# Mixers of a two-block network: forgetting rows, running sums, mask and attention scores as a rounded part and a remainder; short convolutions on another engine

### What does this kernel compute?

```python
a_cs = jnp.cumsum(a, axis=-1)                     # running sums of dt*A in a chunk
l_mat = jnp.exp(segsum(a))
cb = jnp.einsum("bclgn,bcsgn->bgcls", cm, bm)
y_diag = jnp.einsum("bgcls,bgecls,bcsgep->bclgep", cb, l_mat, xdt)
...
cum_f = jnp.transpose(jnp.cumsum(log_f, axis=1), (0, 2, 1))
for i in range(seq // Q_BLOCK):                   # Q_BLOCK 128, seq 512
    s = jnp.einsum("bqhd,bkhd->bhqk", q[:, q0:end], k[:, :end]).astype(jnp.float32) * scale
    s = s + cum_f[:, :, q0:end, None] - cum_f[:, :, None, :end]
    prob = jax.nn.softmax(jnp.where(mask, s, -jnp.inf), axis=-1)
    outs.append(jnp.einsum("bhqk,bkhd->bqhd", prob.astype(v.dtype), v[:, :end]))
...
yg = yg * lax.rsqrt(jnp.mean(jnp.square(yg), axis=-1, keepdims=True) + RMS_EPS)
...
return bg * causal_depthwise_conv(cg * xin, conv_w)      # three taps
```

### Which lines change?

The query and key tiles of the attention are rounded on ScalarE and their remainders taken on VectorE, and the scores become three fp32r passes. The forgetting rows are kept as a rounded row and a remainder row (rows 0 and 32 onwards of a tile that is zero elsewhere), added by one fp32r matmul with a selecting matrix over 128 rows in place of an f32 one over 4 rows; the mask is one fp32r matmul. The running sums of the scan are computed once for all heads by four f32 matmuls, split in the same way, and spread over the partitions by fp32r matmuls. GpSimd prepares the tables and runs the short convolutions, each tap as a multiplication and an addition. On VectorE the inverse roots, the normalisation, the splits of the result and one split of the output weights are placed behind the softmax steps of the same step or in a later one. The diff, without the semaphores and the loop bodies that only call the new functions:

```diff
@@ -378,8 +378,11 @@
         logf = place("logf", [P, 4, FOX_H], F32, after("a_row"))
         a_head = place("a_head", [P, SSD_H], F32, after("logf"))
         cacc = place("cacc", [P, 4, SEQ], F32, used["raw"][0] + 2 * 4 * SLOT)
-        grow = place("grow", [P, 10 * P], F32, after("cacc"))
-        assert after("grow") <= used["w_hi"][0]
+        grow = place("grow", [P, 10 * P], F32R, after("cacc"))
+        crow = place("crow", [P, SEQ], F32R, after("grow"))
+        fqk_hi = place("fqk_hi", [P, 4, SEQ], F32R, used["cacc"][0])
+        fqk_lo = place("fqk_lo", [P, 4, SEQ], F32R, used["proj"][0] + 4 * SEQ * FQ)
+        assert after("crow") <= used["w_hi"][0]
         s_names = ["lmat", "emat", "mmat", "cdec"]
         ss = {n: place(f"ss_{n}", [P, 4, P], F32, ctx0 + 2048 * i) for i, n in enumerate(s_names)}
         xdt = place("xdt", [P, 4, SSD_P], F32, after("ss_cdec"))
@@ -390,7 +393,11 @@
         decs = place("decs", [P, 2, 4, SSD_H], F32, after("csum"))
         fprob = place("fprob", [P, 2, SEQ], F32, after("decs"))
         fprobT = place("fprobT", [P, 2, 4, P], F32, after("fprob"))
-        assert after("fprobT") <= A
+        ident_r = place("ident_r", [P, P], F32R, after("fprobT"))
+        negmask_r = place("negmask_r", [P, P], F32R, after("ident_r"))
+        heads_r = place("heads_r", [P, SSD_H], F32R, after("negmask_r"))
+        assert after("heads_r") <= A
+        sc_t = place("sc_t", [P, 2, SEQ], F32, used["xrow"][0])
         y_hi = place("y_hi", [P, 4, SEQ], F32R, used["proj"][0] + 4 * SEQ * Z)
         y_lo = place("y_lo", [P, 4, SEQ], F32R, used["ss_mmat"][0])
         assert after("y_lo") == used["state"][1] and used["y_hi"][0] >= used["sq_a_lat"][1]
...
@@ -1122,6 +1139,32 @@
                     eng.wait_ge(r_sw, j + 2)
                     eng.tensor_tensor(x, x, mcos[:, 0, :], ALU.mult).then_inc(r_cos, 1)
 
+            def mixer_tables(mx):
+
+                eng.wait_ge(s_ada, mx.x.asum)
+                for t in (grow, crow):
+                    eng.memset(t[:, :].bitcast(F32), 0.0).then_inc(m_tab, 1)
+                eng.tensor_scalar(ident_r[:, :], ident[:, :], 1.0, None, ALU.mult).then_inc(m_tab, 1)
+                eng.tensor_scalar(negmask_r[:, :], negmask[:, :], 1.0, None, ALU.mult).then_inc(m_tab, 1)
+                eng.tensor_tensor(heads_r[:, :], ident[:, 0:SSD_H], ident[:, LO:LO + SSD_H], ALU.add).then_inc(m_tab, 1)
+
+            def short_convs(mx):
+
+                l, lp = mx.l, mx.p
+                for t in range(2):
+                    b = NSC * l + 3 * t
+                    eng.wait_ge(s_evac, lp.e0 + XIN - NX + t + 1)
+                    for k in range(3):
+                        acc, tap = proj[:, XIN + t, :], pc(f"sconv_w_{l}", 3 * t + 2 - k)
+                        if k == 0:
+                            eng.tensor_scalar(acc, proj[:, CG + t, :], tap, None, ALU.mult).then_inc(m_sc, 1)
+                            eng.wait_ge(m_mul, 40 * (l + 1))
+                            continue
+                        eng.tensor_scalar(sc_t[:, k - 1, 0:SEQ - k], proj[:, CG + t, 0:SEQ - k], tap, None, ALU.mult)                           .then_inc(m_sct, 1)
+                        eng.wait_ge(m_sct, 4 * l + 2 * t + k)
+                        eng.wait_ge(m_sc, b + k)
+                        eng.tensor_tensor(acc[:, k:], acc[:, k:], sc_t[:, k - 1, 0:SEQ - k], ALU.add).then_inc(m_sc, 1)
+
             def attention(kind):
                 a = ATT[kind]
 
...
@@ -1526,6 +1573,17 @@
                     eng.wait_ge(m_g, 4 * M + i + 1)
                     eng.activation(grow[0:FOX_H, GOFF[i]:GOFF[i] + n], ps[0:FOX_H, 5, 0:n], ACT.Copy).then_inc(m_gc, 1)
 
+                def running_sums():
+
+                    eng.wait_ge(m_tab, N_MT * (M + 1))
+                    eng.wait_ge(m_cr, M + 1)
+                    eng.activation(crow[0:SSD_H, :], ps[0:SSD_H, 2, :], ACT.Copy).then_inc(m_crh, 1)
+
+                def fox_operand(j):
+
+                    eng.wait_ge(s_evac, lp.e0 + j + 1)
+                    eng.activation(fqk_hi[:, j, :], proj[:, FQ + j, :], ACT.Copy).then_inc(m_fqh, 1)
+
                 def ssd_exp(it):
 
                     i = 8 * M + it
...
@@ -1599,8 +1660,8 @@
                             eng.wait_ge(m_ms, 2 * M + g + 1)
                             eng.activation(ss[("lmat", "emat")[g]][:, :, :].rearrange("p a t -> p (a t)"), ps[:, 2 + g, :],
                                            ACT.Sqrt, scale=1.0 / 256, bias=eps_t[:, 1:2]).then_inc(m_sd, 1)
-                    if x == S_RMS + 2:
-                        for t in range(4):
+                    if x in (S_RMS + 2, S_RMS + 3):
+                        for t in range(2 * (x - S_RMS - 2), 2 * (x - S_RMS - 1)):
                             rounded(t)
                 eng.wait_ge(s_tile, lp.t0 + NTILE)
                 for t in range(4, DC):
@@ -2205,6 +2266,10 @@
                         mm = eng.matmul(ps[:, 3, 2 * P + 32 * i:2 * P + 32 * (i + 1)], m, a, start=True, stop=True,
                                         skip_group_check=True)
                     mm.then_inc(m_cs, 1)
+                    for c in range(4):
+                        mm = eng.matmul(ps[0:SSD_H, 2, c * P:(c + 1) * P], a_row[:, c, :], tri[:, :], start=True, stop=True,
+                                        skip_group_check=True)
+                    mm.then_inc(m_cr, 1)
 
                 def transposes(c):
 
@@ -2224,7 +2289,7 @@
                     if i == 0:
                         eng.wait_ge(m_sp, NSP * (M + 1))
                     else:
-                        eng.wait_ge(m_gc, 4 * M + i)
+                        eng.wait_ge(m_gl, 4 * M + i)
                     for b in range(i - 1, -1, -1):
                         eng.matmul(ps[0:FOX_H, 5, 0:(b + 1) * P], logf[:, b, :],
                                    past[:, 3 - b:4, :].rearrange("p a t -> p (a t)"), start=(b == i - 1), stop=(b == 0),
@@ -2238,13 +2303,16 @@
                     cs = slice(c * P, (c + 1) * P)
                     if it == 0:
                         eng.wait_ge(m_csx, 2 * (M + 1))
+                        eng.wait_ge(m_tab, N_MT * (M + 1))
+                        eng.wait_ge(m_crl, M + 1)
                     if i:
                         eng.wait_ge(m_sexp, 2 * i)
                         eng.wait_ge(m_diff, 2 * i)
                         eng.wait_ge(m_mul, 5 * i)
                     for h in range(4):
-                        eng.matmul(ps[:, 2, h * P:(h + 1) * P], a_row[:, c, 4 * g + h:4 * g + h + 1].broadcast_to([P, P]),
-                                   tri[:, :], start=True, stop=True)
+                        eng.matmul(ps[:, 2, h * P:(h + 1) * P],
+                                   heads_r[:, 4 * g + h:4 * g + h + 1].broadcast_to([P, P]),
+                                   crow[:, cs], start=True, stop=True)
                     eng.matmul(ps[:, 3, 0:P], proj[:, XBC + 4 + g, cs], proj[:, XBC + 6 + g, cs], start=True, stop=True)\
                        .then_inc(m_pre, 1)
 
@@ -2274,15 +2342,17 @@
                     F, (h, i) = 16 * M + f, divmod(f, 4)
                     n, hp = (i + 1) * P, slice((h % 2) * HD, (h % 2 + 1) * HD)
                     if f == 0:
-                        eng.wait_ge(s_evac, lp.e0 + 4)
-                        eng.wait_ge(m_gc, 4 * (M + 1))
+                        eng.wait_ge(m_fql, 4 * (M + 1))
+                        eng.wait_ge(m_gl, 4 * (M + 1))
+                        eng.wait_ge(m_tab, N_MT * (M + 1))
                     if F:
                         eng.wait_ge(m_fp, F)
-                    eng.matmul(ps[:, 5, 0:n], proj[hp, FQ + h // 2, i * P:n], proj[hp, FK + h // 2, 0:n], start=True,
-                               stop=False, skip_group_check=True)
-                    eng.matmul(ps[:, 5, 0:n], ident[0:FOX_H, h:h + 1].broadcast_to([FOX_H, P]),
-                               grow[0:FOX_H, GOFF[i]:GOFF[i] + n], start=False, stop=False, skip_group_check=True)
-                    eng.matmul(ps[:, 5, i * P:n], ident[:, :], negmask[:, :], start=False, stop=True,
+                    q, k = h // 2, 2 + h // 2
+                    passes(ps[:, 5, 0:n], fqk_hi[hp, q, i * P:n], fqk_lo[hp, q, i * P:n], fqk_hi[hp, k, 0:n],
+                           fqk_lo[hp, k, 0:n], True, False)
+                    eng.matmul(ps[:, 5, 0:n], heads_r[:, h:h + 1].broadcast_to([P, P]),
+                               grow[:, GOFF[i]:GOFF[i] + n], start=False, stop=False, skip_group_check=True)
+                    eng.matmul(ps[:, 5, i * P:n], ident_r[:, :], negmask_r[:, :], start=False, stop=True,
                                skip_group_check=True).then_inc(m_fs, 1)
 
                 def fox_turn(f):
@@ -3264,19 +3334,24 @@
                         a = eng.tensor_tensor(proj[:, NX + j, :], src, proj[:, XIN + j - (BG - NX), :], ALU.mult)
                     a.then_inc(s_evac, 1)
 
-                def short_conv(t):
-
-                    b = NSC * M + 3 * t
```

(94 more changed lines are left out.)

### Where does the old version spend its time?

The page is one execution under the profiler, slowest core; times in us unless marked ns, Lnnn a source line. Parts: engine busy times, 40 slices in busy tenths (PEclk is TensorE's granted clock), DMA queues, the critical chain, the costliest instruction groups (busy, mean ns, idle before and its releaser), DMA issues.

```text
span 4064.5 us, 51538 instructions
## 1 busy us (share of the span) xinstructions
PE 3881.5 (95%) x20314; PEld 3248.1 (80%) x20314; DVE 2538.2 (62%) x4089; ACT 1380.8 (34%) x1984; POOL 531.5 (13%) x529
## 2 busy tenths in 40 slices
PE   8999999999999999999999999889999989999998
PEld 6888876888888887778887678778888877888886
DVE  4666666754675667668545479776666366866335
ACT  2212333322232224333223158632211234863223
POOL 1000400300120012011003300050000051103001
PEclk7999999999999999999999989989999999999999
DMA  4554211344343432124332001113323102222221
GB/s 170 200 193 169 89 63 52 119 167 157 128 157 144 166 122 76 42 83 156 135 104 78 32 20 32 64 52 125 125 101 128 56 29 80 64 82 74 100 96 62
DMA packets 71229, 415.97 MB, mean 102 GB/s; under 512 B 8928, under 2 KB 12128, under 8 KB 30048
## 3 DMA queue, kind: packets, MB, share of 16 engines
q1 hardware_dynamic: 69744, 406.63, 28.5%
q10 hardware_dynamic: 1264, 6.29, 0.4%
HBM read 391.92 MB, written 2.10 MB: 97 GB/s over the span
## 4 chain that ended last, share of the span: by engine, by line
PE 78%; DVE 15%; issue 3%; ACT 2%; POOL 2%; DMA 1%; DVEq 0%; SPq 0%; ACTq 0%; POOLq 0%
PE ps L1866 23%; PE ps L1868 22%; PE ps L1867 22%; DVE nmax L3628 2%; DVE w_lo L2674 1%; PE ps L1860 1%; POOL sq_h_lat L1032 1%; PE ps L2568 1%; DVE gp_lo L3645 1%; DVE rstd_lat L2989 1%; DVE x_lat L3000 1%; DVE ada_acc L2760 1%; ACT w_hi L1208 1%; DVE x_lat L3011 1%; PE ps L2106 1%
## 5 line engine op out<-in xcount | busy, mean ns | idle before, releaser
L1866 PE MATMUL ps<-h_hi,w_lo 128*128 128x512 f32 (+2 forms) x2872 | 1100.7, 383 | 75.5 <-DVE h_lo L3019 50.6
L1868 PE MATMUL ps<-h_hi,w_hi 128*128 128x512 f32 (+2 forms) x2872 | 1075.5, 374 | 0.0
L1867 PE MATMUL ps<-h_lo,w_hi 128*128 128x512 f32 (+1 forms) x2800 | 1049.3, 375 | 0.0
L2674 DVE TENSOR_TENSOR w_lo<-raw,w_hi 128x2048 fp32r<-128x2048 f32 (+3 forms) x262 | 562.4, 2147 | 608.0 <-ACT w_hi L1208 607.4
L1208 ACT ACTIVATE w_hi<-raw 128x2048 fp32r<-128x2048 f32 (+3 forms) x262 | 457.8, 1748 | 1364.0 <-PE ps L1868 1164.1
L1866 PEld LDWEIGHTS ps<-h_hi,w_lo 128*128 128x128 f32 (+1 forms) x2872 | 550.2, 192 | 184.9 <-DVE h_lo L3019 40.8
L1868 PEld LDWEIGHTS ps<-h_hi,w_hi 128*128 128x128 f32 (+1 forms) x2872 | 550.3, 192 | 96.7
L1867 PEld LDWEIGHTS ps<-h_lo,w_hi 128*128 128x128 f32 x2800 | 537.4, 192 | 87.9 <-issue 0.5
L1866 PE MATMUL ps<-hid_hi,w_lo 128*128 128x512 f32 (+1 forms) x1272 | 501.6, 394 | 14.3 <-DVE w_lo L2674 6.6
L2760 DVE SCALAR_TENSOR_TENSOR ada_acc<-raw,c_act,ada_acc 128x256 f32<-128x256 f32 x1141 | 499.9, 482 | 16.8
L1868 PE MATMUL ps<-hid_hi,w_hi 128*128 128x512 f32 (+1 forms) x1272 | 491.8, 387 | 0.0
(11 more groups left out here) (469 smaller groups left out, 5959.3 us busy)
## 6 DMA issues: line engine op xcount, KB each, us to landing
raw<-ada SPq DMA_DIRECT2D x114, 1024.0 KB, 4.9
raw<-ffn_in SPq DMA_DIRECT2D x87, 1024.0 KB, 6.7
raw<-mlp_in SPq DMA_DIRECT2D x32, 1024.0 KB, 4.9
raw<-mlp_out SPq DMA_DIRECT2D x32, 1024.0 KB, 5.1
raw<-ffn_out SPq DMA_DIRECT2D x32, 768.0 KB, 4.5
raw<-ffn_out SPq DMA_DIRECT2D x32, 640.0 KB, 3.9
raw<-mix_p SPq DMA_DIRECT2D x14, 1024.0 KB, 4.9
raw<-mix_x SPq DMA_DIRECT2D x8, 1024.0 KB, 4.8
```

Source lines behind the costliest of these rows:

```text
L1866: eng.matmul(out, lo_w, hi_x, start=first, stop=False, skip_group_check=True)
L1867: eng.matmul(out, hi_w, lo_x, start=False, stop=False, skip_group_check=True)
L1868: return eng.matmul(out, hi_w, hi_x, start=False, stop=last, skip_group_check=True)
L2674: eng.tensor_tensor(w_lo[:, slot, 0:ln.width], raw[:, slot, 0:ln.width], w_hi[:, slot, 0:ln.width].bitcast(F32), ALU.subtract).then_inc(s_ ...
```

### How long did it take before?

| what | value |
|---|---|
| time, median of three runs | 4062.2 us (4057.88 to 4062.54) |
| profiled execution: time, span | 4066.21 us, 4064.5 us |
| PE / DVE / ACT / POOL busy, share of the span | 95% / 62% / 34% / 13% |
| chain of work that ended last, by engine | PE 78%, DVE 15%, issue 3%, ACT 2%, POOL 2% |
| first mixer, 565 to 655 us: PE, DVE, ACT, POOL busy | 89.96, 56.66, 34.21, 0.00 us of 90; granted clock 1.00 |
| first mixer, 655 to 690 us: PE, DVE, ACT, POOL busy | 30.39, 23.96, 8.82, 0.00 us of 35; granted clock 0.85 |
| second mixer, 1636 to 1726 us: PE, DVE busy | 89.97, 57.55 us of 90; granted clock 1.00 |
| second mixer, 1726 to 1762 us: PE, DVE busy | 31.41, 23.96 us of 36; granted clock 0.86 |

### What did the forecast say?

TensorE was taken to bound both mixers; scores 10, scan 3.5 less 0.9 for running sums, and end of mixer 7 make 19.6 us per mixer, 39 us for two: 4023 us. Predicted 4025 us, range 4008 to 4046.

### Faster or slower?

Run time went down by 1.0%.

The kernel after took 4017.97 us (median of 4 runs, 4016.48 to 4024.75), the kernel before 4061.8 us beside it (4 runs, 4057.88 to 4062.54). The ratio is 0.9897, 95% interval 0.988 to 0.9914: 44 us less by the medians. The profiled execution of after took 4024.75 us with a span of 4023.0 us, 41.5 us under the span of before.

A forecast was written before the change was run, and what follows sets the result against it.

The forecast's parts named there:

- The score products: Attention scores on TensorE: rounded forms spare about 1.0 us at 512 columns, 0.2 at 128, 10 us per mixer.
- The 0.1 us extra forecast for each of the three passes: Query-key scores at 512 columns: three rounded passes take 0.7 us plus perhaps 0.1 each, about even with f32's 1.05.
- The reason given, that operands with few rows don't load behind the running matmul: Query-key score passes: operands with few rows seem not to load behind the running matmul, perhaps 0.1 us extra per pass.
- The scan: A scan group's four f32 matmuls should halve: 8 x 0.45 = 3.5 us per mixer, less 0.9 for new running sums.
- The end of the mixer: Inverse root behind the softmax: waits of 1 and 2 us, most of the clock kept, 7 us spared per mixer.
- The reason given for that term: End of the mixer: the 3.34 us inverse root ahead of a block's maximum makes TensorE wait 3.92 us, then lowers its clock.
- The short convolutions: About 7 us each on idle GpSimd, with three steps to spare.
- The rival in which short, narrow rounded passes cost more than f32: Such passes cost more; softmax makes TensorE wait every step, dropping its clock: about 4085 us; slower by over 0.2%: 0.04.

### Why was the prediction right, and which terms were off?

The forecast was 4025 us, range 4008 to 4046; 4018 us were measured. The main cause is that the small matmuls between the large passes got cheaper on TensorE, which was busy 89.96 of 90 us in the steady part of a mixer at full clock: 1.29 us for a 512-column block of scores in place of 2.34, and 0.40 us for the four matmuls that spread the scan's running sums in place of 0.89. The second cause is that VectorE's work around the last softmax blocks stops TensorE less: 2.5 us of waits per mixer in place of 4.6, and no time at 1.2 GHz behind them in place of about 10 us. Both mixers together take 299.8 us in place of 341.1 us from the dt transposes to the output projection. With the scores alone put back to f32 the two took 318.4 us and the kernel 4036 us; with the whole new placement of VectorE's work alone, and nothing else of the change, the two took 327.3 us and the kernel 4050 us.

- The score products. The forecast was 10 us per mixer: about even for queries and keys, 0.8 us spared on a 512-column forgetting row, 0.1 on the mask. By the starts of the matmuls it is 11.6 us: 1.05, 0.87, 0.67 and 0.32 us for 512, 384, 256 and 128 columns, four heads. The term was a little small, at the narrower blocks above all: 0.2 us was forecast for 128 columns and 0.32 measured, about 1.0 for 512 columns and 1.05 measured. The mask step takes 0.06 us behind a wide matmul, where 0.12 was forecast. The 0.1 us extra forecast for each of the three passes over 64 rows is right in sum and wrong in place: the passes of 512 columns take 0.33, 0.24 and 0.32 us from start to start and the forgetting row behind them 0.34, where a pass in a row of like ones takes 0.23. So there are three extras, but the middle pass has none and the forgetting row, for which 0.23 was forecast, has one. The reason given, that operands with few rows don't load behind the running matmul, therefore doesn't hold for the middle pass; the extra stands where the number of rows changes. With the scores back in f32 the mixers were 9.3 us longer each, not 11.6, mostly because the longer steps cover 1.8 of the 2.5 us that TensorE now waits.
- The scan. The forecast was 0.45 us per group, 3.5 us per mixer, less 0.9 for the running sums. The four matmuls went from 0.89 to 0.40 us from start to start (the 1.05 us that the forecast names is the length of the merged row; the 0.45 is half of 0.89), and with them alone back in f32 the first mixer was 3.6 us longer. The running sums cost 1.06 us: between the last of the chunk sums and the first transpose there are now 1.29 us from start to start (530.64 to 531.93) where there were 0.23.
- The end of the mixer. The forecast was waits of 1 and 2 us and most of the clock kept, 7 us per mixer. The waits are 0.68 and 1.85 us in place of 0.69 and 3.92, and the clock is 1.00 in place of 0.85 over 35 us: 2.1 us and about 5 us, the latter an estimate from that mean. With this placement alone in the old kernel, each mixer was 6.9 us shorter.
- The reason given for that term was incomplete, so its size is partly luck. It spoke of the inverse root behind the softmax, as if that were enough. With only the roots and the normalisation between them moved, the old kernel stayed at 4062.5 us: the second root, the second convolution and the second normalisation then stood ahead of the last block's maximum, TensorE waited 7.65 us there, and waits of 9.2 us in all per mixer ate what the clock gave back. It needs other work off that place too. The change takes the convolutions to GpSimd, and moves the second normalisation one step later and the split of the output weights two; in the old kernel, moving the second convolution with them did the same.
- The short convolutions. The forecast was 7 us each on GpSimd with steps to spare; in the first mixer they took 7.2 and 7.6 us from first start to last end (637.70 to 644.91 and 650.76 to 658.40), and TensorE waited for neither. With them back on VectorE the mixers were 5.4 us longer together, 0.4 us per mixer or less by waits and nearly all the rest by a lower clock (0.96 and 0.92 over the last 44 and 43 us). Since the clock also varies where the waits are the same, as told below, GpSimd's share is likely and not shown. The forecast had no term of its own for this.
- The rival in which short, narrow rounded passes cost more than f32, and the softmax stops TensorE in every step, had no part in it. The narrowest block, three passes of 128 columns over 64 rows with forgetting row and mask, takes 0.75 us in place of 1.07, and between 565 and 635 us TensorE is busy 69.47 of 70 us.

Undone one at a time in the kernel after, scores (18.6 us), scan less the running sums (8.8 - 2.1 = 6.7), roots (9.2) and convolutions (5.4) come to 39.9 of the 41.3 us. Part of the agreement is luck, since the terms overlap at the end of the mixer: the clock is counted wherever it falls. Added up as sizes per mixer, 11.6 + 3.6 - 1.06 + 7.1 = 21.2 us stand against the 20.6 us by which a mixer shrank and the 19.6 us of the forecast; what takes the 0.6 us isn't shown.

What stays open is what exactly makes the clock fall. In the kernel before, behind a wait of 3.92 us, and in the change with the roots ahead of the softmax again, behind one of 3.62 us in the first mixer, TensorE was at 1.2 GHz for about 10 us. In the old kernel with the whole new placement, waits of 1.53 and 0.75 us left the mean clock at 1.00. The length of the waits alone doesn't settle it. Waits of 0.68 and 1.85 us left the clock at 1.00 in both mixers of the change; with the scan spread in f32 again the waits were the same, and the mean was 1.00 in one mixer and 0.96 over 40 us in the other. And behind 7.65 us, with the roots alone moved in the old kernel, the mean was 0.92 over 45 us, higher than the 0.89 over 48 us behind the 3.92 us. A mean of 0.96 over 40 us costs about 1.6 us (an estimate), so each stretch above is uncertain by about that much per mixer.

### What carries over to other kernels?

Where TensorE is busy throughout, small f32 matmuls inside the stream can be worth splitting into a rounded part and a remainder. At 512 columns a product over 64 rows took 1.05 us in f32 and 0.89 us as three rounded passes, and the forgetting row, which needs one pass only, went from 1.05 to 0.34 us. Most of the gain lies in what needs a single pass, and in wide blocks: the whole block shrank by 1.05 us at 512 columns and by 0.32 us at 128. When long vector work is moved behind a latency chain, list everything that then stands ahead of the next link of the chain: moving the root alone shifted a wait of 3.9 us to the next block and made it 7.65 us, while moving all of it saved 12 us. A wait can cost twice, once as idle time and once as a lowered clock behind it (3.9 us of waiting and about 5 us of clock here), so removing a few microseconds of waiting can pay more than their length.

### What did the runs show of the hardware?

- A step of TensorE beside a change of the number of rows is about 0.1 us longer at 512 columns. In f32, a 512-column product over 64 rows or over 4 rows, each with products of other row numbers on both sides, took 1.05 us (two records), while the mean squares, f32 over 128 rows and 512 columns, took 0.43 us per record: 0.86 for two. In the rounded form the three passes over 64 rows and the forgetting row over 128 rows behind them took 0.33, 0.24, 0.32 and 0.34 us, where like passes take 0.23: the extra stands behind the change to 64 rows and on both sides of the change back, not between like passes. In the trace of the kernel after, the weight loads of the first pass and of the forgetting row start together with their matmuls (583.45 and 584.34 us), while that of the middle pass starts 0.22 us ahead of it (583.56 against 583.78 us). Whether the selecting matrix has a part in the forgetting row's 0.34 us, no run separates. At 128 columns the steps are 0.16, 0.12, 0.20 and 0.16 us. The Trainium skill, TensorEngine Tiling (Array Packing), Key Properties, says that changing the tiling mode drains the engine; the steps of 0.33 and 0.32 us beside 0.24 agree with it.
- VectorE's scaling by a per-row value slows down beside GpSimd; its inverse root doesn't. The scaling of 128x384 probabilities took 0.69 us at 652.52 us, inside a GpSimd multiplication (652.31 us, 1.57 us long), against 0.42 us before; the 128x512 inverse root took 3.34 to 3.35 us with or without GpSimd's work. The Trainium skill, SBUF — State Buffer, on its two separate sides, describes a port pair that VectorE and GpSimd hold in turn for a whole instruction. The slowing agrees with a shared port. On waiting for the whole instruction the rows go both ways. That scaling ended at 653.21 us, before GpSimd's multiplication at 653.88, which doesn't fit; but the scaling of 128x128 probabilities at 638.72 us took 0.62 us in place of 0.29 and ended at 639.34, just behind the GpSimd multiplication that ended at 639.26, which does. Ends on GpSimd are rough in the profile, and no run settles it.
